# Paged key and value blocks in another order in SBUF, read by TensorE with a step of 128 bytes

## The chip, the cores and the metric

One core of one Trainium2 chip runs the program. The metric is the device time of one execution in microseconds. Three timed runs of the kernel before gave 5215.81, 5219.68 and 5222.65 us; their median is 5219.68 us.

## The reference

The program is one inference step of one decoder layer, for a prompt of 2048 tokens and for 8 samples that each have a cache of 8192 past tokens in pages of 128. The change touches only the compressed branch of the attention. There the raw keys and values are cut into blocks of 32 tokens, and each block becomes one vector per head:

```python
CMP_BLOCK, PAGE_SIZE, N_KV, HEAD_DIM = 32, 128, 2, 64

def compress(x_raw, pe, w):
    B, Tk = x_raw.shape[:2]
    xb = x_raw.reshape(B, Tk // CMP_BLOCK, CMP_BLOCK, N_KV, HEAD_DIM) + pe[:, None, :]
    return jnp.einsum('bnlgd,lde->bnge', xb, w)

# samples: the past comes out of a paged pool
past_kc = cc_l[page_table, :, 0].reshape(bs, -1, N_KV, HEAD_DIM)
past_vc = cc_l[page_table, :, 1].reshape(bs, -1, N_KV, HEAD_DIM)
k = rmsnorm(compress(kc_raw, pe[0], w[0]), k_norm_c)
v = compress(vc_raw, pe[1], w[1])
```

So for each block n the sum runs over the 32 tokens l of the block and the 64 features d. A page of 128 tokens holds 4 blocks. All other parts of the layer (projection, the three attention branches, the MLP, the gated embedding) are the same in both kernels.

## The kernel before

The program runs in stages with a barrier between them: `project` (input projection, short convolution), `compress`, `prompt_keys`, four times `prompt`, `sample`, `tail` (output projection, MLP). All matrices are float32. TensorE carries out a float32 matmul as two records in the trace, each with its own weight load, so 64 matmuls show as 128.

`compress` handles the 8 x 64 pages in 16 chunks of 32 pages (NPG). There are two buffers, `pg[0]` and `pg[1]`, of 32 KB per partition, used in turn. A page goes with one DMA from `cache_cmp` in HBM into its place in the buffer: 128 partitions (2 kv heads x 64 features), 1 KB each, which holds the 128 keys and the 128 values of the page. The page's number is read from the page table into a register first. `load_pages` (L387 to L399) is run by two queues, SP for pages 0 to 15 of a chunk and ACT for pages 16 to 31. For each chunk a queue waits until TensorE has used up the buffer (`s_done[b]`, L391), and then twice reads eight page numbers (L395) and issues eight DMAs (L398).

TensorE waits until all 32 pages of a chunk have landed (L469 to L470 wait for `s_pg[b]` and for the copy out of PSUM), and then runs `chunk` (L461 to L466): for keys and for values 32 matmuls, one for each token l of a block, which add up in one PSUM bank. The stationary operand is the 128x128 weight matrix of token l, `wc[:, kv, l]`; the moving operand is token l of all 128 blocks of the chunk, one column each. VectorE then copies the sums to `kcT` and `vcT` (L504, L505).

The order of the tokens within a page in the buffer is the matter of the change. In the kernel before the host lays a page out as (k or v, token l, block n), `[2, 32, 4]`, so `pg[b][:, :, kv, l]` is 32 runs (one per page) of 4 neighbouring floats, 16 bytes, and the runs lie 1 KB apart.

After the 16 chunks the same buffer `pg[0]` takes the prompt's own 2048 tokens in natural order (L431 to L433, two DMAs of 1 MB, views `kvp` with 8 KB in one piece per partition). The 17th call of `chunk` reads them with a step of 32 floats, `kvp[kv][:, l::CB]`, 64 columns each 128 bytes from the last. Then follow the norm of the keys (L445 to L523) and the transposes of the values (L489).

Of the kernel before, what the change touches and what calls it, by code (L numbers as in the profile page):

```python
# [28 lines left out]
SEQ = 2048  # L29
# [6 lines left out]
HD = 64  # L36
# [4 lines left out]
PAGE = 128  # L41
NPAGE = PAST // PAGE
CB = 32
BANDW = 1024
LINEW = 1152
NCP = SEQ // CB
# [70 lines left out]
def ds(a, n):  # L117
    return bass.ds(a, n)
# [228 lines left out]
def compress(nc, d, t):  # L347


    NPG = 32  # L350
    plain = t["plain"]
    with ExitStack() as ctx:
        sb = lambda n, s, dt=F32: ctx.enter_context(nc.sbuf_tensor(n, s, dt))
        pb = lambda n, s: ctx.enter_context(nc.psum_tensor(n, s, F32))
        sem = ctx.enter_context(semaphores(nc, "cp_"))
        wc = sb("w_cmp_sb", [128, 2, CB, 128])
        pe_t = sb("cmp_pe_sb", [128, 2, CB])
        cvec = sb("pe_compressed", [128, 2])
        gk = sb("k_norm_cmp", [128, 1])
        pg = [sb(f"pages{b}", [128, NPG, 2, CB, 4]) for b in range(2)]  # L360
        ptab = sb("page_table_sb", [1, NB * NPAGE], I32)
        kcT, vcT = t["kcT"], sb("vcT", [128, NCP + NCS])
        cps = [pb(f"ps_cmp{b}", [128, 512]) for b in range(2)]
# [3 lines left out]
        cmask = sb("cmask", [128, BANDW])  # L367
        lps = pb("ps_line", [NH, 3, 512])
        line_parts = ((0, 512), (512, 512), (1024, 128))
        sq = pg[0][:, 0:2].rearrange("p a b c d -> p (a b c d)")  # L370
        rt = pg[0][:, 2:4].rearrange("p a b c d -> p (a b c d)")
        kvp = [pg[0][:, 16 * kv:16 * kv + 16].rearrange("p a b c d -> p (a b c d)")[:, 0:SEQ] for kv in range(2)]
        s_z, s_w, s_c, s_cv, s_cvd, s_pr, s_sq, s_sum, s_rt, s_rc, s_kn, s_tr, s_te = (sem(n) for n in (
            "weights_cleared", "weights_loaded", "consts_loaded", "pe_summed", "pe_copied",
            "prompt_loaded", "squared", "squares_summed", "root", "reciprocal", "k_normed", "v_transposed", "v_copied"))
# [1 line left out]
        s_pg, s_done, s_ev = ([sem(f"{n}{b}") for b in range(2)] for n in ("pages", "chunk_summed", "chunk_copied"))  # L377
# [9 lines left out]
        def load_pages(eng, side):  # L387

            with eng.Fori(0, NCH // 2) as i:
                for b in range(2):  # L390
                    eng.wait_ge(s_done[b], ONE + i)  # L391
                    plain(eng)
                    with eng.Fori(0, HALF // AT_ONCE) as j:
                        base = j * AT_ONCE + HALF * side
                        pages = [eng.value_load(ptab[0:1, ds(i * (2 * NPG) + (base + (NPG * b + x)), 1)], min_val=0,  # L395
                                                max_val=d["cache_cmp"].shape[0] - 1) for x in range(AT_ONCE)]
                        for x, page in enumerate(pages):
                            eng.dma_start(pg[b][:, ds(base + x, 1)].rearrange("p a k l n -> p (a k l n)"),  # L398
                                          d["cache_cmp"][ds(page, 1)].rearrange("a p n -> (a p) n")).then_inc(s_pg[b], 16)  # L399

        with nc.Block() as block:
            @block.gpsimd
            def _(pool):
                own = Own(pool, ONE)
                for kv in range(2):
                    own(pool.memset(wc[:, kv], 0.0), s_z, 2)
                pool.dma_start(relb[:], d["rel_bias"]).then_inc(s_ri, 16)
                pool.dma_start(oneh[:], d["onehot"]).then_inc(s_ri, 16)
                pool.dma_start(cmask[:], d["cmask"]).then_inc(s_cm, 16)
                pool.wait_ge(s_line, 3)  # L410
                pool.dma_start(d["line"], line[:]).then_inc(s_st, 16)
                pool.wait_ge(s_st, 16)
                every = bass.AP(tensor=d["line"].tensor, offset=0, ap=[[0, 128], [1, NH * LINEW]])
                pool.dma_start(d["skew"], every).then_inc(s_st, 16)
                pool.wait_ge(s_st, 32)

                src = bass.AP(tensor=d["skew"].tensor, offset=128,
                              ap=[[NH * LINEW - 1, 128], [LINEW, NH], [1, BANDW]])
                pool.dma_start(t["band"][:], src).then_inc(s_band, 16)

            @block.sync
            def _(sp):
                for a, b in ((pe_t, "cmp_pe"), (gk, "k_norm_cmp"), (ptab, "page_table")):
                    sp.dma_start(a[:], d[b]).then_inc(s_c, 16)
                sp.wait_ge(s_z, ONE + 2)
                for g in range(2):
                    for kv in range(2):
                        sp.dma_start(wc[64 * g:64 * g + 64, kv, :, 64 * g:64 * g + 64], d["w_cmp"][kv]).then_inc(s_w, 16)
                sp.wait_ge(s_c, ONE + 48)
                load_pages(sp, 0)  # L430
                sp.wait_ge(s_done[0], ONE + NCH // 2)  # L431
                for kv in range(2):
                    sp.dma_start(kvp[kv], d["kvT"][kv, :, 0:SEQ]).then_inc(s_pr, 16)  # L433

            @block.scalar
            def _(act):
                act.wait_ge(s_c, ONE + 48)
                load_pages(act, 1)
                for i, (a, n) in enumerate(pieces):
                    if i:  # L440
                        act.wait_ge(s_kn, ONE + i)
                    else:
                        act.wait_ge(s_ev[0], ONE + NCH // 2 + 1)
                        act.wait_ge(s_ev[1], ONE + NCH // 2)
                    act.activation(sq[:, 0:n], kcT[:, a:a + n], ACT.Square).then_inc(s_sq, 1)  # L445
                    act.wait_ge(s_sum, ONE + i + 1)
                    act.activation(rt[:, 0:n], sps[:, 0:n], ACT.Sqrt, bias=t["eps"][:]).then_inc(s_rt, 1)

            @block.tensor
            def _(pe):  # L450
                pe.wait_ge(s_ri, 32)
                for i, (a, n) in enumerate(line_parts):
                    pe.matmul(lps[:, i, 0:n], relb[:], oneh[:, a:a + n], start=True, stop=True).then_inc(s_lm, 1)
                pe.wait_ge(s_w, ONE + 64)
                pe.wait_ge(s_c, ONE + 48)
                for kv in range(2):
                    for l in range(CB):
                        mm = pe.matmul(sps[:, kv:kv + 1], wc[:, kv, l], pe_t[:, kv, l:l + 1], start=(l == 0), stop=(l == CB - 1))
                mm.then_inc(s_cv, 1)

                def chunk(b, n, tokens):  # L461
                    for kv in range(2):
                        for l in range(CB):
                            mm = pe.matmul(cps[b][:, 128 * kv:128 * kv + n], wc[:, kv, l], tokens(kv, l), start=(l == 0),  # L464
                                           stop=(l == CB - 1))
                    mm.then_inc(s_done[b], 1)  # L466
                with pe.Fori(0, NCH // 2) as i:
                    for b in range(2):
                        pe.wait_ge(s_pg[b], ONE + 16 * NPG * (i + 1))  # L469
                        pe.wait_ge(s_ev[b], ONE + i)  # L470
                        chunk(b, 128, lambda kv, l: pg[b][:, :, kv, l])
                pe.wait_ge(s_pr, ONE + 32)
                pe.wait_ge(s_ev[0], ONE + NCH // 2)
                chunk(0, NCP, lambda kv, l: kvp[kv][:, l::CB])
                for i, (a, n) in enumerate(pieces):
                    pe.wait_ge(s_sq, ONE + i + 1)
                    if i:
                        pe.wait_ge(s_rt, ONE + i)
                    else:
                        pe.wait_ge(s_cvd, ONE + 1)  # L480
                    pe.matmul(sps[:, 0:n], t["ones_hd"][:], sq[:, 0:n], start=True, stop=True).then_inc(s_sum, 1)

                for q in range(5):
                    if q:
                        pe.wait_ge(s_te, ONE + q)
                    if q < 4:
                        for j in range(4):
                            a = NCP + 512 * q + 128 * j
                            mm = pe.transpose(tps[:, j], vcT[:, a:a + 128], t["ident"][:])  # L489
                    else:  # L490
                        mm = pe.transpose(tps[0:NCP, 0], vcT[:, 0:NCP], t["ident"][:])
                    mm.then_inc(s_tr, 1)
# [1168 lines left out]
def lay_out(x):  # L1661

    a = {k: np.asarray(v) for k, v in x.items()}
    A = np.ascontiguousarray
# [12 lines left out]
    r = {"xT": tok(a["x_prompt"], a["x_sample"], 8), "pT": tok(a["p_prompt"], a["p_sample"], 2)}  # L1677
# [9 lines left out]
    r["state_conv"] = A(a["state_conv"][0].reshape(NB, 2, 4, 128).transpose(3, 2, 1, 0))  # L1687
    r["rel_bias"] = a["rel_bias"]

    r["cache_cmp"] = A(a["cache_cmp_kv"][0].reshape(-1, 4, CB, 2, 2, HD).transpose(0, 4, 5, 3, 2, 1).reshape(-1, 128, 2 * PAGE))  # L1690
    r["page_table"] = A(a["page_table"].reshape(1, -1))
    r["w_cmp"] = A(a["w_cmp"][0].transpose(0, 2, 1, 3))
    r["cmp_pe"] = A(np.concatenate([a["cmp_pe"][0].transpose(2, 0, 1)] * 2))
# [46 lines left out]
```

## Time and profile before

| what | value |
|---|---|
| median of three timed runs | 5219.68 us |
| the profiled execution's own time | 5222.65 us |
| its span in the trace | 5219.9 us |
| TensorE matmul busy | 4702.5 us, 90% of the span |
| TensorE weight loads busy | 4011.8 us, 77% |
| VectorE, ScalarE, GpSimd busy | 1181.9, 867.4, 203.8 us |
| mean granted TensorE clock | 0.929 of full speed |
| matmuls of the `chunk` calls (L464) | 2176 records, 279.1 us busy |

The span is the time from the first to the last instruction. A share of busy time is a mean over stages that have different limits, so the stage that the change touches is read by itself. The `chunk` calls run from 879 to 1232 us of the span.

### The profile page before, as it was taken

What the parts mean: (1) busy time and instruction counts of PE and PEld (TensorE: products, weight loads), DVE (VectorE), ACT (ScalarE), POOL (GpSimd) and SP (SyncE); (2) the same over time, 40 slices, a digit from 0 to 9 for tenths busy, and PEclk for the clock granted to TensorE, in tenths of its full rate; (3) what the DMA queues carried; (4) which work ended last, traced back from release to release, by engine and by line L of the source; (5) the groups of instructions that cost most, each with busy time, mean ns of one, the idle gap of its engine ahead of it and who ended that gap; (6) DMA issues with size and microseconds to landing.
All of it is one profiled execution on the core that took longest, in us unless ns stands there. A gap on an engine that the chain in (4) does not pass through costs nothing. (4 is left out here: it accounts for less than half of the span.)

```text
span 5219.9 us, 69054 instructions
## 1 busy us (share of the span) xinstructions
PE 4702.5 (90%) x24624; PEld 4011.8 (77%) x24624; DVE 1181.9 (23%) x2834; ACT 867.4 (17%) x1552; POOL 203.8 (4%) x200
## 2 busy tenths in 40 slices
PE   7898895775889899899926999999999999999999
PEld 6787785774667777677726888888888888888888
DVE  3334331003444443443300100021001100021001
ACT  0001100000444444444400100010001100010000
POOL 0000000000221110111000000000000000000000
PEclk9999996886889899999955999999999999999999
DMA  3011006662000000000022232223222232222221
GB/s 144 9 36 45 11 18 180 196 199 89 17 15 13 11 9 8 11 7 6 5 60 99 69 109 77 73 89 109 74 76 83 80 109 77 73 89 77 74 75 65
DMA packets 222450, 348.01 MB, mean 67 GB/s; under 512 B 49347, under 2 KB 149500, under 8 KB 221349
## 3 DMA queue, kind: packets, MB, share of 16 engines
q1 hardware_dynamic: 170700, 295.96, 17.6%
q10 hardware_dynamic: 50105, 39.60, 2.6%
q0 software_dynamic: 1440, 9.62, 0.5%
q8 instruction: 141, 2.31, 0.2%
q14 instruction: 64, 0.52, 0.0%
HBM read 313.28 MB, written 36.56 MB: 67 GB/s over the span
## 5 line engine op out<-in xcount | busy, mean ns | idle before, releaser
L1475 PE MATMUL ps_t<-h_normed,w_ring 128*128 128x257 f32 x5120 | 1116.6, 379 | 1.4
L1475 PEld LDWEIGHTS ps_t<-h_normed,w_ring 128*128 128x128 f32 x5120 | 964.4, 189 | 152.3 <-DVE h_normed L1565 10.0
L1453 PE MATMUL ps_t<-ff,w_ring 128*128 128x257 f32 x4096 | 889.1, 379 | 2.8 <-ACT ff L1543 2.8
L1453 PEld LDWEIGHTS ps_t<-ff,w_ring 128*128 128x128 f32 x4096 | 772.8, 189 | 119.0 <-ACT ff L1543 4.4
L246 PE MATMUL ps_z<-a_chunk,w_in_sb 128*128 128x257 f32 x2816 | 624.2, 383 | 50.1 <-DVE a_chunk L284 31.7
L246 PEld LDWEIGHTS ps_z<-a_chunk,w_in_sb 128*128 128x128 f32 x2816 | 537.3, 191 | 133.0 <-DVE a_chunk L284 33.0
L842 ACT ACTIVATE PT_pr<-ps_p 128x512 f32<-128x512 f32 (+1 forms) x576 | 312.1, 543 | 534.1 <-PE ps_p L747 494.5
L464 PE MATMUL ps_cmp<-pages,w_cmp_sb 128*128 128x128 f32 (+1 forms) x2176 | 279.1, 297 | 82.0 <-DMA pages<-in_cache_cmp 82.0
L464 PEld LDWEIGHTS ps_cmp<-pages,w_cmp_sb 128*128 128x128 f32 x2176 | 276.2, 212 | 84.7 <-DMA pages<-in_cache_cmp 84.7
L731 PE MATMUL ps_s<-ks_pr,q_sel_pr 128*128 128x512 f32 (+2 forms) x832 | 319.9, 510 | 16.8 <-DVE chunk_max_pr L952 16.8
L772 PE MATMUL ps_o<-vs_pr,PT_pr 128*128 128x64 f32 x2560 | 320.2, 269 | 0.0
L772 PEld LDWEIGHTS ps_o<-vs_pr,PT_pr 128*128 128x128 f32 x2560 | 310.7, 192 | 0.0
L1570 DVE TENSOR_TENSOR ff<-ff 128x514 f32<-128x514 f32 x128 | 89.0, 695 | 793.9 <-ACT ff L1543 793.9
L1453 PE MATMUL ps_t<-mix_chunk,w_ring 128*128 128x257 f32 x1024 | 226.0, 383 | 24.5 <-DMA w_ring<-in_w_tail 22.4
L1453 PEld LDWEIGHTS ps_t<-mix_chunk,w_ring 128*128 128x128 f32 x1024 | 195.0, 191 | 55.3 <-issue 22.6
L1531 ACT ACTIVATE h_square<-h 128x514 f32<-128x514 f32 x64 | 40.4, 632 | 1131.1 <-PE ps_hs L1446 840.0
L1573 DVE TENSOR_TENSOR h<-ps_t,h 128x514 f32<-128x514 f32 x32 | 22.2, 694 | 866.8 <-PE ps_t L1453 866.8
L731 PEld LDWEIGHTS ps_s<-ks_pr,q_sel_pr 128*128 128x128 f32 x832 | 138.2, 191 | 98.8 <-issue 74.8
L1543 ACT ACTIVATE ff<-ps_t 128x514 f32<-128x514 f32 x128 | 76.8, 600 | 814.7 <-PE ps_t L1475 814.7
L747 PEld LDWEIGHTS ps_p<-ident,S_sel_pr 128*128 128x128 f32 x1280 | 155.0, 150 | 61.9 <-issue 61.8
L747 PE MATMUL ps_p<-ident,S_sel_pr 128*128 128x128 f32 x1280 | 194.0, 274 | 6.4 <-ACT S_sel_pr L833 6.3
L772 PE MATMUL ps_o<-vw_pr,PT_pr 128*128 (+1 forms) x1216 | 179.4, 290 | 0.0
(249 smaller groups left out, 3377.3 us busy)
## 6 DMA issues: line engine op xcount, KB each, us to landing
w_ring<-in_w_tail SPq DMA_DIRECT2D x328, 512.0 KB, 3.5
pages<-in_cache_cmp ACTq DMA_DIRECT2D x256, 128.0 KB, 2.6
pages<-in_cache_cmp SPq DMA_DIRECT2D x256, 128.0 KB, 3.3
w_in_sb<-in_w_in SPq DMA_DIRECT2D x22, 512.0 KB
x_chunk<-in_xT SPq DMA_DIRECT2D x4, 2056.0 KB
mix_chunk<-scratch_mixT SPq DMA_DIRECT2D x4, 2056.0 KB
x_chunk_t<-in_xT SPq DMA_DIRECT2D x4, 2056.0 KB
out_yT<-h SPq DMA_DIRECT2D x32, 257.0 KB
```

The source lines that it names most:

```text
L246: mm = pe.matmul(o, wg[:, k] if name == "g" else win[:, m, k], aT[:, k, h * HF:(h + 1) * HF], start=(k == 0), stop=(k == KT - 1))
L464: mm = pe.matmul(cps[b][:, 128 * kv:128 * kv + n], wc[:, kv, l], tokens(kv, l), start=(l == 0), stop=(l == CB - 1))
L731: mm = pe.matmul(sp_[k % 3][:, 0:n], q(r), keys, start=True, stop=True)
L747: mm = pe.transpose(tp_[q % 2][:, y], buf(j, 512 * gi + 128 * y, 128), t["ident"][:])
L772: mm = pe.matmul(O[BR[kind]][:, h], PT[:, q % 4, y], v, start=(gi == 0 and y == 0), stop=(gi == n - 1 and y == groups(j)[gi] - 1))
L842: act.activation(PT[0:rows, q % 4, 0:n], tp_[q % 2][0:rows, 0:n], ACT.Copy).then_inc(s_pte, 1)
L1453: mm = pe.matmul(zp[zi][:, hh, 0:HF], w[:, i], src[:, k, hh * HF:(hh + 1) * HF], start=(first and i == 0), stop=(final and i == len(ks) - ...
L1475: mm = pe.matmul(zp[(m + 1) % 3][:, hh, 0:HF], w[:, k], a[:, k, hh * HF:(hh + 1) * HF], start=(k == 0), stop=(k == KT - 1), skip_group_che ...
L1531: act.activation(sq[:, k % 2], h[:, k], ACT.Square).then_inc(s_sq, 1)
L1543: act.activation(W(ff[:, m]), V(zp[(m + 1) % 3]), ACT.Relu).then_inc(s_ut, 1)
L1570: own(dve.tensor_tensor(ff[:, m], ff[:, m], ff[:, m], ALU.mult), s_f, FT)
L1573: own(dve.tensor_tensor(W(h[:, m]), V(zp[m % 3]), W(h[:, m]), ALU.add), s_h2, KT)
```

## The change

The order of a page in SBUF and in HBM becomes (k or v, token), `[2, 128]`, the natural order of the tokens. `cache_cmp` is laid out that way by the host. Token l of the four blocks of a page is then `pg[b][:, 0:np_, kv, l::CB]`: four floats that lie 128 bytes apart, and the next page's four 1 KB after the first. The prompt's tokens are put into the same form, 16 pieces of 512 bytes per partition, and read by the same expression. Sizes, buffers, waits and the number of instructions stay.

```diff
-        pg = [sb(f"pages{b}", [128, NPG, 2, CB, 4]) for b in range(2)]
+        pg = [sb(f"pages{b}", [128, NPG, 2, PAGE]) for b in range(2)]
...
-        kvp = [pg[0][:, 16 * kv:16 * kv + 16].rearrange("p a b c d -> p (a b c d)")[:, 0:SEQ] for kv in range(2)]
...
-                            eng.dma_start(pg[b][:, ds(base + x, 1)].rearrange("p a k l n -> p (a k l n)"),
-                                          d["cache_cmp"][ds(page, 1)].rearrange("a p n -> (a p) n")).then_inc(s_pg[b], 16)
+                            eng.dma_start(pg[b][:, ds(base + x, 1)].rearrange("p a k n -> p (a k) n"),
+                                          d["cache_cmp"][ds(page, 1)].rearrange("a p k n -> (a p) k n")).then_inc(s_pg[b], 16)
...
-                    sp.dma_start(kvp[kv], d["kvT"][kv, :, 0:SEQ]).then_inc(s_pr, 16)
+                    sp.dma_start(pg[0][:, 0:SEQ // PAGE, kv, :],
+                                 d["kvT"][kv, :, 0:SEQ].rearrange("p (a n) -> p a n", n=PAGE)).then_inc(s_pr, 16)
...
-                def chunk(b, n, tokens):
+                def chunk(b, np_):
                     for kv in range(2):
                         for l in range(CB):
-                            mm = pe.matmul(cps[b][:, 128 * kv:128 * kv + n], wc[:, kv, l], tokens(kv, l), start=(l == 0),
-                                           stop=(l == CB - 1))
+                            mm = pe.matmul(cps[b][:, 128 * kv:128 * kv + 4 * np_], wc[:, kv, l],
+                                           pg[b][:, 0:np_, kv, l::CB], start=(l == 0), stop=(l == CB - 1))
...
-                        chunk(b, 128, lambda kv, l: pg[b][:, :, kv, l])
+                        chunk(b, NPG)
...
-                chunk(0, NCP, lambda kv, l: kvp[kv][:, l::CB])
+                chunk(0, SEQ // PAGE)
...
-    r["cache_cmp"] = A(a["cache_cmp_kv"][0].reshape(-1, 4, CB, 2, 2, HD).transpose(0, 4, 5, 3, 2, 1).reshape(-1, 128, 2 * PAGE))
+    r["cache_cmp"] = A(a["cache_cmp_kv"][0].transpose(0, 3, 4, 2, 1).reshape(-1, 128, 2, PAGE))
```

No engine's row of instructions changes its order or its length. On the SP queue, at the end of the page loads, there stood before (x is the number of equal rows; 128x256 is partitions x elements of a page):

```order
L398 DMA pages<-in_cache_cmp 128x256
L393 REGISTER_ALU
L393 COMPARE_AND_BRANCH
L389 REGISTER_ALU
L389 COMPARE_AND_BRANCH
L433 DMA pages<-out_kvT 128x2048 x2
L401 UNCONDITIONAL_BRANCH
```

and with the change, where the same lines have a number one lower:

```order
L397 DMA pages<-in_cache_cmp 128x256
L392 REGISTER_ALU
L392 COMPARE_AND_BRANCH
L388 REGISTER_ALU
L388 COMPARE_AND_BRANCH
L432 DMA pages<-out_kvT 128x16x128 x2
L400 UNCONDITIONAL_BRANCH
```

A page's DMA is one run of 256 floats per partition in both; only the two DMAs of the prompt are cut into 16 runs of 128 floats per partition.

## Rows read from the trace of the kernel before

**Rows 1.** The page, part 2: 40 slices of 130.5 us; tenths busy, clock, DMA, GB/s

```profile
PE   7898895775889899899926999999999999999999
PEclk9999996886889899999955999999999999999999
DMA  3011006662000000000022232223222232222221
```

**Rows 2.** Windows: length, busy time (instructions) by engine, granted clock, DMA share, GB/s

```profile
core 0: us, PE busy (x) PEld busy (x) DVE busy (x) ACT busy (x) POOL busy (x), PEclk, DMA share, GB/s
879.00:1232.00 353.00, 279.09 (x2176) 276.24 (x2176) 19.31 (x42) 0.07 (x1) 0.00 (x0) 0.87 0.58 177
1232.00:1300.00 68.00, 16.13 (x42) 8.29 (x43) 29.71 (x41) 5.76 (x10) 7.30 (x5) 0.52 0.23 64
```

**Rows 3.** Waits, 820 to 1270 us: who waited for whom, us, times, longest

```profile
DVE kcT_sb L504 <- PE ps_cmp L464: 342.1, 17, 28.8
PE ps_cmp L464 <- DMA pages<-in_cache_cmp: 82.0, 15, 12.1
```

**Rows 4.** Groups by form, 820 to 1235 us: count, busy us, mean ns, idle before

```profile
L464 PEld LDWEIGHTS ps_cmp<-pages,w_cmp_sb 128*128 128x128 f32 x2176 | 276.2, 212 | 84.7 <-DMA pages<-in_cache_cmp 84.7
L464 PE MATMUL ps_cmp<-pages,w_cmp_sb 128*128 128x128 f32 x2048 | 264.8, 298 | 82.0 <-DMA pages<-in_cache_cmp 82.0
L464 PE MATMUL ps_cmp<-pages,w_cmp_sb 128*128 128x64 f32 x128 | 14.4, 289 | 0.0
```

**Rows 5.** Timeline of TensorE by chunk: start, length, what, idle before

```profile
879.22 30.94 PE L464 MATMUL ps_cmp<-pages,w_cmp_sb 128*128 128x128 f32 x256 [8.88 <-DMA pages<-in_cache_cmp]
922.23 17.30 PE L464 MATMUL ps_cmp<-pages,w_cmp_sb 128*128 128x128 f32 x128 [12.07 <-DMA pages<-in_cache_cmp]
942.07 15.98 PE L464 MATMUL ps_cmp<-pages,w_cmp_sb 128*128 128x128 f32 x128 [2.54 <-DMA pages<-in_cache_cmp]
...
986.18 16.10 PE L464 MATMUL ps_cmp<-pages,w_cmp_sb 128*128 128x128 f32 x128 [4.55 <-DMA pages<-in_cache_cmp]
1007.54 17.31 PE L464 MATMUL ps_cmp<-pages,w_cmp_sb 128*128 128x128 f32 x128 [5.26 <-DMA pages<-in_cache_cmp]
1028.15 17.24 PE L464 MATMUL ps_cmp<-pages,w_cmp_sb 128*128 128x128 f32 x128 [3.30 <-DMA pages<-in_cache_cmp]
1050.61 16.30 PE L464 MATMUL ps_cmp<-pages,w_cmp_sb 128*128 128x128 f32 x128 [5.22 <-DMA pages<-in_cache_cmp]
...
1179.09 16.89 PE L464 MATMUL ps_cmp<-pages,w_cmp_sb 128*128 128x128 f32 x128 [4.27 <-DMA pages<-in_cache_cmp]
1200.91 30.47 PE L464 MATMUL ps_cmp<-pages,w_cmp_sb 128*128 128x128 f32 x256 [4.93 <-DMA pages<-in_cache_cmp]
```

**Rows 6.** Timeline of the SP queue, 982.5 to 1003.5 and 1190 to 1200 us

```profile
988.98 14.43 SPq L398 DMA_DIRECT2D pages<-in_cache_cmp  x15
...
1198.17 0.83 SPq L433 DMA_DIRECT2D pages<-out_kvT  x2
```

**Rows 7.** Timeline of small windows: matmuls and weight loads of three forms

```profile
1204.76 0.61 PE L464 MATMUL ps_cmp<-pages,w_cmp_sb 128*128 128x128 f32 x4
1204.87 0.42 PEld L464 LDWEIGHTS ps_cmp<-pages,w_cmp_sb 128*128 128x128 f32 x3
...
1219.81 1.41 PE L464 MATMUL ps_cmp<-pages,w_cmp_sb 128*128 128x64 f32 x11
1219.84 1.31 PEld L464 LDWEIGHTS ps_cmp<-pages,w_cmp_sb 128*128 128x128 f32 x11
...
1392.28 0.50 PE L772 MATMUL ps_o<-vw_pr,PT_pr 128*128 128x64 f32 x3
1392.33 0.30 PEld L772 LDWEIGHTS ps_o<-vw_pr,PT_pr 128*128 128x128 f32 x2
```

**Rows 8.** The same view where a series of 64-column matmuls begins

```profile
1216.93 0.60 PE L464 MATMUL ps_cmp<-pages,w_cmp_sb 128*128 128x64 f32 x4
1217.03 0.40 PE L464 MATMUL ps_cmp<-pages,w_cmp_sb 128*128 128x64 f32 x2
...
1392.22 0.22 PE L772 MATMUL ps_o<-vw_pr,PT_pr 128*128 128x64 f32 x1
```

**Rows 9.** Lines L464 and L772, short windows: ns min/median/max, first and last start

```profile
L464 PE MATMUL ps_cmp<-pages,w_cmp_sb x127: 287/290/295, 1217.0 to 1231.1; 128*128 128x64 f32 x127
...
L772 PE MATMUL ps_o<-vw_pr,PT_pr x16: 222/275/275, 1390.0 to 1392.9; 128*128 128x64 f32 x16
```

More of the change, by code:

```diff
@@ L369, in compress @@
         line_parts = ((0, 512), (512, 512), (1024, 128))
-        sq = pg[0][:, 0:2].rearrange("p a b c d -> p (a b c d)")
-        rt = pg[0][:, 2:4].rearrange("p a b c d -> p (a b c d)")
-        kvp = [pg[0][:, 16 * kv:16 * kv + 16].rearrange("p a b c d -> p (a b c d)")[:, 0:SEQ] for kv in range(2)]
+        sq = pg[0][:, 0:2, :, :].rearrange("p a b c -> p (a b c)")
+        rt = pg[0][:, 2:4, :, :].rearrange("p a b c -> p (a b c)")
         s_z, s_w, s_c, s_cv, s_cvd, s_pr, s_sq, s_sum, s_rt, s_rc, s_kn, s_tr, s_te = (sem(n) for n in (
```

## The prediction

> **What bounds the kernel now.** I read the page's slices first, to place the stage. TensorE is busy nearly everywhere, except where `compress` runs (slices 6 to 9), and there the DMA row is at its highest and the granted clock falls to between 0.6 and 0.8 [rows 1]. The window of the `chunk` calls has 279 us of matmul in 353 us, at a mean clock of 0.87 [rows 2]. The waits name what fills the rest: TensorE waited 82.0 us, in 15 pieces, for pages, while VectorE waited only for TensorE [rows 3].
>
> The timeline by chunk shows how the two meet [rows 5]. A chunk takes 16 to 17.3 us, then TensorE idles 2.5 to 5.3 us, and the starts from 1007.54 to 1200.91 lie (1200.91 - 1007.54) / 9 = 21.5 us apart. Each buffer goes round a loop: TensorE ends a chunk, the queues load the buffer again, TensorE starts on it. The chunk from 986.18 ended at 1002.28 and the next in that buffer began at 1028.15, 25.9 us later; 1024.85 to 1050.61 is 25.8. The first, 895.9 (14.3 us before the first row ends) to 922.23, is 26.3. I call this L = 26.0 us. Two buffers share the loop, so the period is (L + P) / 2, P being a chunk's time: (26.0 + 16.7) / 2 = 21.4, as seen. L is mostly issue: in the load that follows the end at 981.6 an SP queue needs until 988.98 for its first DMA and until 1003.4 for its fifteenth of sixteen [rows 6], some 21.5 to 22 us for a chunk, and about 4 us later TensorE starts. So a longer P is paid at half its size until P reaches L, and fully from there. A shorter P gives nothing, as the queue alone needs 21.5.
>
> **What the change adds.** Instructions, waits and page DMAs are the same. What differs is how TensorE fetches the moving operand: 128 floats in groups of four neighbours before, 128 floats each 128 bytes or more from the last after. The kernel before holds one series of this kind, the prompt's 64-column matmuls, and the same shape without a step in the attention, so the price is read there.
>
> At a first look it is nothing: 128 records took 14.4 us [rows 4], 0.112 us each, just like a 128-column record of the other chunks (14.3 us for 128, at full clock). But the weight loads set that pace; the 11 loads from 1219.84 and the 11 matmuls beside them both go at 0.112 us [rows 7]. A 64-column matmul has slack beneath it, a 128-column one has none: its record starts 0.11 us before the next load, which is one whole period [rows 7].
>
> How much of the slack is used shows in three rows:
> - In a steady series a record opens and waits for its weights. Without a step it waits 0.05 us (1392.28 to 1392.33), with it 0.03 us (1219.81 to 1219.84) [rows 7]. So the fetch of 64 columns takes 0.112 - 0.03 = 0.08 us instead of 0.06.
> - Where a series begins there is no such wait. Two neighbours without a step start 0.06 us apart (1392.22 and 1392.28), two with the step 0.10 us (1216.93 and 1217.03) [rows 7, 8].
> - A record with the step lasts 290 ns, not 275, though it has waited 0.02 us less [rows 9]; that is 0.035 us more than 0.055, or 0.09 us.
>
> For 64 columns this is 0.08 to 0.10 us, and it can't be over 0.112, or the pace would show it. For 128 columns it doubles: 0.16 to 0.20, at most 0.22 us, against 0.11 now. I take 0.198 (twice 0.10, less the few ns that don't grow with columns), since the first pair is the only one measured without a wait.
>
> The pace of a record is then set by the fetch, 0.198 us, and no longer by the weight load, 0.112 us, and P = 128 x 0.198 = 25.3 us.
>
> The sum: chunks 0 and 1 stand back to back from 879.22, then seven loops of L + P follow, so the last page chunk ends at 879.22 + 0.5 + 9P + 7L, where 0.5 us is for the half-speed clock at the start. With 25.3 and 26.0 that is 879.7 + 227.7 + 182.0 = 1289.4 us. Before, it ended within the last row of the timeline, 14.4 us (the prompt's chunk [rows 4]) before 1231.4, at 1217.0 [rows 5]. The difference is +72 us. TensorE now idles about 0.4 us a period, so I count no half-speed phases in P; a phase would add little, since at half speed a record without the step would take 2 x 0.11 us, hardly more than 0.198.
>
> The Trainium skill, SBUF — State Buffer, Specifications (TRN2), says that SBUF is read in lines of 16 bytes, that full bandwidth needs two or more hits in a line, and that each step to a new line costs extra. The trace agrees, with 0.10 against 0.06 us. The old order has four hits a line and the new one a single hit, so by the rule every one of the 2048 records pays; by the cover of the weight loads alone none would and the sum would be 0. The rows, with +72 us, side with the rule.
>
> **Edits that cost nothing.** The prompt's chunk keeps its 64 columns with the same step, so its 14.3 us stay under the weight loads; only if the page jumps made the stream longer than 0.112 us would it grow, by the same share as above. The prompt's two DMAs become 2 x 128 x 16 = 4096 runs of 512 bytes. They are issued right after the last even chunk (1198.17 before [rows 6]) and needed one chunk later, a cover of 25 us instead of 19. A chunk of pages, 4096 runs of 1 KB, lands within 26 us, most of it issue, which two DMAs don't have; so 0 to 1 us, and I take 0. What follows, 1232 to 1300, is a chain of norms at half clock with little TensorE in it [rows 2], and moves as a whole.
>
> Against the profiled execution's own time, 5222.65 us, this is 5294.7; that run is 3 us above the median of the runs, 5219.68, and from the median it is 5292 us. The own range of this case, 0.190 to 0.208 us a record, is P = 24.3 to 26.6 and 5284 to 5308 us.
>
> **Rivals.**
> - *The step doubles the stream* (0.20). For it: 0.112 us per 64 columns is not excluded, and reading ahead during the 0.03 us wait would make the steady rows look better than they are. Against it: the first pair, 0.10. Then a record takes 2 x 0.109 = 0.218, P = 27.9 is above L, TensorE alone sets the pace, and the end is at 879.7 + 16 x 27.9 = 1326.1: +109, 5329 us. The extreme, 0.222 us, is +117 or 5337.
> - *The smaller price* (0.26). The steady rows are right, 0.08 per 64 columns: 0.164, P = 21.0, end at 879.7 + 189.0 + 182.0 = 1250.7: +34, 5254 us. Or the slow fetch comes only from the weight load that runs beside it: then 88 columns pass in the load's 0.112 us, the 40 that are left stream at full rate, 0.035 us, a record takes 0.147, P = 18.8. The queue's 21.5 us then bind in part, and I get +16 to +20, 5236 to 5240 us.
> - *No price: the weight load still covers it* (0.09), the case that ends on the other side. The place is the fetch of one record; it decides at 0.112 us. The 14.4 us of the prompt's chunk speak for it, and the new pattern isn't the measured one: groups of four with a 1 KB pitch may fall better on the memory than 64 equal steps. Against it: the slack is already half used at 64 columns. Then P stays and the time is 5220 us, within 0.2% (10 us, about what a measurement of this kernel tells from no change).
> - *Faster through the clock* (0.03). The half-speed phases cost a chunk 2.4 us (16.7 against 14.3). If fuller use of TensorE ended them with records that still take 0.118 us, P would be 15.1. But the queue's 21.5 us hold the period, as now; at best the early chunks gain, some 13 us in all, 5207 us. And a shorter P makes the idle gaps longer, while the clock falls even after a gap of 2.5 us.
>
> **How the numbers follow.** My forecast has 0.42, so the cases sum to 1. All but the last two are slower by more than 0.2%: 0.88; within 0.2% 0.09; faster 0.03. The range runs from 5240, the low end of the smaller price, to 5338, the extreme of the doubled stream, and leaves out about 0.2.
>
> **What would show it.** In the profile after, the 128-column records of L464 should start 0.19 to 0.21 us apart and the chunks last 24 to 27 us, with idle gaps of under 1.5 us and a granted clock near 1.0 in the window; L stays 26 us and the 64-column records 0.112 us. PE's wait for pages falls from 82.0 to some 15 us, 9 of it ahead of the first chunk. VectorE's wait at L504 grows by about 72 us. I am wrong if the records keep 0.112 us, if L changes, or if time appears outside 879 to 1310 us.

## The result, and the profile after

The changed kernel takes 5333.95 us (median of 4 timed runs, 5327.94 to 5337.42) against 5217.75 us (4 runs, 5214.65 to 5222.65) for the kernel before: a ratio of 1.0221, 95% interval 1.0208 to 1.0233. It is 116 us slower. The time lies in the predicted range (5240 to 5338), but the likeliest case said 5292 us, with 5284 to 5308 us as its own range, and missed. The rival "the step doubles the stream", with 5329 us and a chance of 0.20, is what happened.

The page of the changed kernel, with the busy engines and the slices (the first answers to the table of before, the rest to [rows 1]; the slices are 133.3 us each here):

```profile
span 5330.7 us, 69054 instructions
PE 4885.4 (92%) x24624; PEld 4169.7 (78%) x24624; DVE 1182.2 (22%) x2834; ACT 866.9 (16%) x1552; POOL 203.6 (4%) x200
...
PE   7898896999588989989964899999999999999999
...
PEclk9999996999688999999975899999999999999999
DMA  3001006444100000000012232223222232222221
```

The same number of instructions, but TensorE is busy 183 us longer. In slices 7 to 9 (counted from 0, 933 to 1333 us) it is now at 9, its clock too, and the DMA engines are at 4, where they had stood at 6 in slices 6 to 8 before: the loads used to be waited for, and now they wait.

The stage in windows (columns: length, busy time and instructions by engine, granted clock, DMA share, GB/s), the waits, and the groups by form, which answer to [rows 2], [rows 3] and [rows 4]:

```profile
879.00:1350.00 471.00, 466.52 (x2178) 437.22 (x2178) 19.65 (x43) 1.32 (x2) 0.00 (x0) 0.99 0.44 134
...
DVE kcT_sb L504 <- PE ps_cmp L464: 456.7, 17, 38.9
...
L464 PE MATMUL ps_cmp<-pages,w_cmp_sb 128*128 128x128 f32 x2048 | 450.8, 397 | 10.4 <-DMA pages<-in_cache_cmp 10.4
L464 PEld LDWEIGHTS ps_cmp<-pages,w_cmp_sb 128*128 128x128 f32 x2176 | 436.9, 206 | 38.6 <-DMA pages<-in_cache_cmp 10.5
L464 PE MATMUL ps_cmp<-pages,w_cmp_sb 128*128 128x64 f32 x128 | 14.6, 290 | 0.0
```

2048 records take 450.8 us, 0.220 us each, and the only wait for pages left is the one ahead of the first chunk, 10.4 us in place of 82.0. The prompt's 64-column records still take 14.6 us, as against 14.4.

The timeline of TensorE, which answers to [rows 5] (start, length, what, idle before), has one row where there were 15:

```profile
881.07 465.21 PE L464 MATMUL ps_cmp<-pages,w_cmp_sb 128*128 128x128 f32 x2176 [10.45 <-DMA pages<-in_cache_cmp]
1347.51 1.31 PE L481 MATMUL ps_cmp_sum<-pages,ones_hd 128*128 128x512 f32 x2 [1.23 <-ACT pages L445]
```

The whole difference is in this row. It is 465.2 us long; before, the calls of `chunk` ran from 879.22 to 1231.38, 352.2 us [rows 5]. That is 113 us more, against 110.8 us between the two spans and 116 us between the medians. The stage began 1.9 us later and what follows was 4 us shorter, both within what single runs differ by.

### The profile page after: what moved, and what is told of

The parts are those of the page before. It is cut to its first block and busy times, and to the rows that moved or that the text cites. A ratio compares the mean times of both kernels' runs of the same rounds, so it can differ in the third digit from the quotient of the medians.

```text
span 5330.7 us, 69054 instructions
## 1 busy us (share of the span) xinstructions
PE 4885.4 (92%) x24624; PEld 4169.7 (78%) x24624; DVE 1182.2 (22%) x2834; ACT 866.9 (16%) x1552; POOL 203.6 (4%) x200
## 5 line engine op out<-in xcount | busy, mean ns | idle before, releaser
L464 PE MATMUL ps_cmp<-pages,w_cmp_sb 128*128 128x128 f32 (+1 forms) x2176 | 465.2, 391 | 10.4 <-DMA pages<-in_cache_cmp 10.4
L464 PEld LDWEIGHTS ps_cmp<-pages,w_cmp_sb 128*128 128x128 f32 x2176 | 436.9, 206 | 38.6 <-DMA pages<-in_cache_cmp 10.5
L772 PE MATMUL ps_o<-vs_pr,PT_pr 128*128 128x64 f32 x2560 | 321.0, 269 | 0.0
L772 PEld LDWEIGHTS ps_o<-vs_pr,PT_pr 128*128 128x128 f32 x2560 | 311.6, 192 | 0.0
L1573 DVE TENSOR_TENSOR h<-ps_t,h 128x514 f32<-128x514 f32 x32 | 22.2, 694 | 866.8 <-PE ps_t L1453 866.8
L772 PE MATMUL ps_o<-vw_pr,PT_pr 128*128 (+1 forms) x1216 | 177.9, 288 | 0.0
```

Source lines behind the costliest of these rows:

```text
L464: mm = pe.matmul(cps[b][:, 128 * kv:128 * kv + 4 * np_], wc[:, kv, l], pg[b][:, 0:np_, kv, l::CB], start=(l == 0), stop=(l == CB - 1))
L772: mm = pe.matmul(O[BR[kind]][:, h], PT[:, q % 4, y], v, start=(gi == 0 and y == 0), stop=(gi == n - 1 and y == groups(j)[gi] - 1))
```

## The experiments

All are compared with the kernel before, run on the same chip beside them. Six of them have an interval (the first four and the two with three queues); the others were timed once and are read by their traces.

**The page's new place, with the old way of reading.** In the page chunks four neighbouring floats are read. By an oversight the edit also holds for the prompt's chunk, other than the expectation says; its sums are wrong too, and its reads are neighbours as well.

```diff
-                                           pg[b][:, 0:np_, kv, l::CB], start=(l == 0), stop=(l == CB - 1))
+                                           pg[b][:, 0:np_, kv, 4 * l:4 * l + 4], start=(l == 0), stop=(l == CB - 1))
```

> The changed kernel, its page layout and all its DMAs, but the page chunks read four neighbouring floats of each page (4l to 4l+3) in place of four with the step, so the sums are over other tokens; the prompt's chunk is as changed. Theory 1 (the step of the moving operand is the whole cause): records of 128 columns 0.112 us apart, chunks of 16 to 17.3 us, idle gaps and half-speed phases back, time within 0.2% of the kernel before, 5218 us. Theory 2 (the new order of the page or the prompt's 512-byte pieces slow the loads or their landing): time stays above 5260 us.

Measured: 5222.01 us against 5224.07 us, ratio 0.9993 (0.9983 to 1.0003). The gaps and the pace are back, here in its groups by form:

```profile
L464 PE MATMUL ps_cmp<-pages,w_cmp_sb 128*128 128x128 f32 x2048 | 261.6, 296 | 85.6 <-DMA pages<-in_cache_cmp 85.6
...
L464 PE MATMUL ps_cmp<-pages,w_cmp_sb 128*128 128x64 f32 x128 | 14.4, 275 | 0.0
```

The layout and both kinds of DMA cost nothing. The last row is a gift of the oversight: in the same place, the prompt's 64-column records last 275 ns when they read neighbours and 290 ns with the step, while the series takes 14.4 to 14.6 us either way.

**The old place, with the new way of reading.** Only the page chunks' operand of the kernel before is changed.

```diff
-                        chunk(b, 128, lambda kv, l: pg[b][:, :, kv, l])
+                        chunk(b, 128, lambda kv, l: pg[b][:, :, kv].rearrange("p a l n -> p a (l n)")[:, :, l::CB])
```

> The kernel before, with only the page chunks' moving operand read with the step of 32 floats (four per page, pages 1 KB apart), so the sums are over other tokens; layout, DMAs and the prompt's chunk as before. Theory 1: all of the loss, records 0.220 us apart, 5334 us (5325 to 5340). Theory 2: within 0.2% of the kernel before.

Measured: 5335.48 us, ratio 1.0210 (1.0193 to 1.0227), and the same 450.8 us in 2048 records as in the changed kernel. The step of the moving operand is the whole cause.

**Half of the matmuls with the step.**

```diff
-                                           pg[b][:, 0:np_, kv, l::CB], start=(l == 0), stop=(l == CB - 1))
+                                           pg[b][:, 0:np_, kv, l::CB] if l % 2 or np_ < NPG else pg[b][:, 0:np_, kv, 4 * l:4 * l + 4],
+                                           start=(l == 0), stop=(l == CB - 1))
```

> The changed kernel, where the matmuls of even tokens l read four neighbouring floats (4l to 4l+3, other tokens than asked) and those of odd l read with the step. P is 64 x 0.112 + 64 x 0.220 = 21.2 us. If the loop of two buffers sets the period, (L + P) / 2 = 23.6 us with L = 26.0: the end of the page chunks at 879.7 + 9 x 21.2 + 7 x 26.0 = 1252.5 us, +35, so 5253 us (5245 to 5262). If every us of P were paid in full: 16 x (21.2 - 16.7) = +72, 5290 us. If P were free until L = 26 us: 5218 us.

Measured: 5266.96 us against 5224.07 us, which is 43 us between the medians; the ratio is 1.0075 (1.0058 to 1.0092), so +39 us (30 to 48). That is neither of the two rivals, and a little over the loop's +35; the time itself lies 5 us above the stated range, as the kernel before beside it took 5224 us and not 5218. Its timeline of TensorE:

```profile
929.98 43.43 PE L464 MATMUL ps_cmp<-pages,w_cmp_sb 128*128 128x128 f32 x256 [4.42 <-DMA pages<-in_cache_cmp]
978.23 43.34 PE L464 MATMUL ps_cmp<-pages,w_cmp_sb 128*128 128x128 f32 x256 [4.82 <-DMA pages<-in_cache_cmp]
1025.96 24.33 PE L464 MATMUL ps_cmp<-pages,w_cmp_sb 128*128 128x128 f32 x141 [4.38 <-DMA pages<-in_cache_cmp]
```

Two chunks stand back to back and then TensorE waits 4 to 5 us. The second chunk of a pair runs at full clock and takes the expected 21.2 us, so the first takes 43.43 - 21.2 = 22.2 us: the clock fell in each gap (the stage has a mean of 0.94), and the first chunk pays 1 us for it. From one pair to the next are 978.23 - 929.98 = 48.25 us, which leaves L = 48.25 - 22.2 = 26.0 us. Eight pairs with 1 us each make the few us that the expectation lacked. The loop with L = 26 stands.

**Only the prompt's chunk in the new form.**

```diff
-                    sp.dma_start(kvp[kv], d["kvT"][kv, :, 0:SEQ]).then_inc(s_pr, 16)
+                    sp.dma_start(pg[0].rearrange("p a k l n -> p a k (l n)")[:, 0:SEQ // PAGE, kv, :],
+                                 d["kvT"][kv, :, 0:SEQ].rearrange("p (a n) -> p a n", n=PAGE)).then_inc(s_pr, 16)
...
-                chunk(0, NCP, lambda kv, l: kvp[kv][:, l::CB])
+                chunk(0, NCP, lambda kv, l: pg[0].rearrange("p a k l n -> p a k (l n)")[:, 0:SEQ // PAGE, kv, l::CB])
```

> The kernel before, with only the prompt's own chunk in the new form: two DMAs of 16 x 128 floats per partition, and the 64 columns read in groups of four with the pages 1 KB apart. Theory 1: 0 to 1 us for the DMAs (their landing is covered by a chunk of 16 us here, less cover than in the changed kernel) and 0.113 in place of 0.1115 us a record, under 1 us in all: same time, 5218 us. Theory 2: the 512-byte pieces land late, and TensorE waits for them some us ahead of the 17th chunk.

Measured: 5223.45 us, ratio 0.9997 (0.9987 to 1.0006). The SP queue and TensorE in its timeline:

```profile
1199.63 3.67 SPq L433 DMA_DIRECT2D pages<-out_kvT  x2
...
1202.18 30.47 PE L465 MATMUL ps_cmp<-pages,w_cmp_sb 128*128 128x128 f32 x256 [4.80 <-DMA pages<-in_cache_cmp]
```

The two DMAs with 16 pieces per partition keep the queue for 3.67 us instead of 0.83 [rows 6], but the chunk of 16 us and the prompt's chunk after it run without a gap, 30.47 us as before [rows 5].

**Other steps and runs.** Four kernels change only which four floats of a page the page chunks read (other tokens than asked; the prompt's chunk is as changed). Only the operand of the page chunks is shown, one line for each kernel:

```python
pg[b][:, :, kv, 4 * (l % 30):4 * (l % 30) + 8:2]                                  # step of 8 bytes
pg[b][:, :, kv, 4 * (l % 28):4 * (l % 28) + 16:4]                                 # step of 16 bytes
pg[b][:, :, kv].rearrange("p a (h r) -> p a h r", h=2)[:, :, :, 2 * l:2 * l + 2]  # two pairs
pg[b][:, :, kv, 3 * l:3 * l + 4]                                                  # run of 4, any start
```

> The changed kernel, where the page chunks read four floats of each page with a step of 2 floats, starting at a multiple of 16 bytes (other tokens than asked); the prompt's chunk as changed. Line theory (what costs is each new 16-byte line, 1.67 ns at the least, while a column costs 0.83): two columns a line, 64 lines x 1.67 = 0.107, so records 0.112 us apart and 5222 us. Rival (any step between columns costs): 0.22 us and 5334 us.

> The same with a step of 4 floats: four neighbouring 16-byte lines a page, one column each. Line theory: 128 lines x 1.67 + 6 = 0.220 us a record and 5334 us. Rival (it is the distance of 128 bytes, by which the columns fall on the same part of the memory): well under 0.22, 0.112 to 0.16 us, 5222 to 5255 us.

> The same with two pairs of neighbouring floats a page, the pairs 256 bytes apart. Line theory: 64 lines x 1.67 = 0.107, records 0.112 us apart, 5222 us. Rival (every break in the run costs, whatever stands in a line): between 0.12 and 0.17 us a record, 5225 to 5260 us.

> The changed kernel, where the page chunks read four neighbouring floats of each page, starting at float 3l (other tokens than asked), so that three runs of four cross from one 16-byte line into the next: 56 to 64 lines for 128 columns. Line theory: 64 x 1.67 = 0.107, under the weight load: records 0.112 us apart, 5222 us. Rival (a run that isn't aligned costs): over 0.12 us a record.

Measured, one timed execution each: 5223.4, 5330.1, 5216.3 and 5226.2 us, against 5218.0 for the kernel before beside the first three and a median of 5223.2 beside the fourth. Small windows of their timelines, in this order:

```profile
1209.81 2.40 PE L464 MATMUL ps_cmp<-pages,w_cmp_sb 128*128 128x128 f32 x20
...
1209.61 2.58 PE L464 MATMUL ps_cmp<-pages,w_cmp_sb 128*128 128x128 f32 x11
...
1209.82 2.40 PE L464 MATMUL ps_cmp<-pages,w_cmp_sb 128*128 128x128 f32 x20
...
1214.73 7.50 PE L464 MATMUL ps_cmp<-pages,w_cmp_sb 128*128 128x128 f32 x61
```

The pace is the length less one record, divided by the records less one: (2.40 - 0.28) / 19 = 0.112 us for the step of 8 bytes, (2.58 - 0.40) / 10 = 0.218 for 16 bytes, 0.112 for the pairs, and (7.50 - 0.29) / 60 = 0.120 for the run with any start. So it is not the distance: 16 bytes cost what 128 do, and a jump of 256 bytes between pairs costs nothing. What counts is how many columns lie in one line of 16 bytes: with four or two, 0.112; with one, 0.220. The fourth kernel missed its 0.112, and the record starts at full clock tell why: where the four floats fall 2 + 2 into two lines the median is 0.113 to 0.115 us, where they fall 3 + 1 or 1 + 3 it is 0.125 to 0.128. The line with a single column is the one that costs, even when its neighbour is fuller.

The 0.112 us is also the pace of the weight loads, so by itself it is only an upper limit for the fetch. The length of a record (ns, min/median/max) tells a little more; here it is for the kernel before, the step of 8 bytes and the pairs:

```profile
L464 PE MATMUL ps_cmp<-pages,w_cmp_sb x92: 275/275/275, 1205.8 to 1215.9; 128*128 128x128 f32 x92
...
L464 PE MATMUL ps_cmp<-pages,w_cmp_sb x87: 270/272/277, 1205.8 to 1215.4; 128*128 128x128 f32 x87
...
L464 PE MATMUL ps_cmp<-pages,w_cmp_sb x87: 269/272/275, 1204.8 to 1214.4; 128*128 128x128 f32 x87
```

The slow fetch of the prompt's 64 columns, though covered, had lengthened its records from 275 to 290 ns. With two columns in a line nothing of the kind shows: 272 ns, against 275 with four.

**80 columns.** All matmuls of a page chunk but the first of each sum take 20 of the 32 pages.

```diff
-                            mm = pe.matmul(cps[b][:, 128 * kv:128 * kv + 4 * np_], wc[:, kv, l],
-                                           pg[b][:, 0:np_, kv, l::CB], start=(l == 0), stop=(l == CB - 1))
+                            n = 20 if l and np_ == NPG else np_
+                            mm = pe.matmul(cps[b][:, 128 * kv:128 * kv + 4 * n], wc[:, kv, l],
+                                           pg[b][:, 0:n, kv, l::CB], start=(l == 0), stop=(l == CB - 1))
```

> The changed kernel, where all matmuls of a page chunk but those of token 0 take the first 20 pages only, 80 columns (the sums of the other 12 pages lack 31 tokens). It tells what rate per column stood behind the 64-column rows of the kernel before. Full doubling (6 + 1.67 a column): 0.140 us a record. The rate of the first pair of the prompt's chunk, which the prediction took (0.10 per 64): 0.125. The rate of its steady rows (0.08 per 64): the weight load covers it, 0.112. P is 17.9, 16.0 or 14.3 us, the time about 5232, 5222 or 5220 us.

Measured: 5335.1 us in one timed execution, far from all three. Its window has the cause:

```profile
884.00:1340.00 456.00, 456.00 (x2140) 456.00 (x2139) 18.83 (x40) 0.00 (x0) 0.00 (x0) 0.50 0.43 135
```

TensorE never stopped, yet the granted clock stayed at 0.50 (1.2 GHz) to the end of the stage. The weight load then takes 456.00 / 2140 = 0.213 us and hides any fetch, so the run says nothing about the rate per column beyond 0.213 us as an upper limit. It was a failed experiment, and a second thing by the way: a chunk of shorter matmuls cost as much as the step.

**Four widths.** The same question, with most records left wide so that the clock would go up.

```diff
-                            mm = pe.matmul(cps[b][:, 128 * kv:128 * kv + 4 * np_], wc[:, kv, l],
-                                           pg[b][:, 0:np_, kv, l::CB], start=(l == 0), stop=(l == CB - 1))
+                            n = (32, 24, 20, 16)[l // 8] if kv and np_ == NPG else np_
+                            mm = pe.matmul(cps[b][:, 128 * kv:128 * kv + 4 * n], wc[:, kv, l],
+                                           pg[b][:, 0:n, kv, l::CB], start=(l == 0), stop=(l == CB - 1))
```

> The changed kernel, where the values' matmuls of a page chunk take fewer pages with growing token: 128 columns for tokens 0 to 7, then 96, 80 and 64 columns for eight tokens each (the sums lack those tokens for the other pages). TensorE's clock should go up here as in the changed kernel, since three quarters of the keys' and values' columns stay. Read from the start-to-start times of each width at full clock. Full doubling (6 ns + 1.67 a column): 0.220, 0.166, 0.140, 0.113 us. The rate of the pair that the prediction took (0.10 us per 64): 0.150 and 0.125 for 96 and 80 columns. The rate of the steady rows (0.08 per 64): 0.125 and 0.112. P falls to about 25 us by the first, below L = 26, so the time is some 60 to 75 us above the kernel before.

Measured: 5287.5 us in one timed execution against 5219.1, +68, and a mean clock of 0.97 in the stage. Small windows within one width each, from one chunk, then where three chunks begin:

```profile
1009.63 2.60 PE L465 MATMUL ps_cmp<-pages,w_cmp_sb 128*128 128x128 f32 x11
1024.31 2.34 PE L465 MATMUL ps_cmp<-pages,w_cmp_sb 128*128 128x96 f32 x13
1026.95 2.14 PE L465 MATMUL ps_cmp<-pages,w_cmp_sb 128*128 128x80 f32 x14
1029.17 1.88 PE L465 MATMUL ps_cmp<-pages,w_cmp_sb 128*128 128x64 f32 x15
...
981.77 24.50 PE L465 MATMUL ps_cmp<-pages,w_cmp_sb 128*128 128x128 f32 x128 [0.94 <-DMA pages<-in_cache_cmp]
1006.50 24.55 PE L465 MATMUL ps_cmp<-pages,w_cmp_sb 128*128 128x128 f32 x128 [0.23 <-DMA pages<-in_cache_cmp]
1032.62 27.58 PE L465 MATMUL ps_cmp<-pages,w_cmp_sb 128*128 128x128 f32 x142 [1.58 <-DMA pages<-in_cache_cmp]
```

Their records last 0.40, 0.34, 0.32 and 0.29 us, so the paces are (2.60 - 0.40) / 10 = 0.220, (2.34 - 0.34) / 12 = 0.167, (2.14 - 0.32) / 13 = 0.140 and (1.88 - 0.29) / 14 = 0.114 us. The full doubling said 0.220, 0.166, 0.140 and 0.113; the rate that the prediction took said 0.150 for 96 and 0.125 for 80 columns. So the fetch takes 1.67 ns a column and a few ns more, and at 64 columns it meets the weight load almost exactly. The 64-column rows of the kernel before had next to no slack left.

**A third queue for the loads.** The GpSimd queue takes 8 pages of a chunk and SP and ACT 12 each, in the kernel before and in the changed one. The core of the edit, with a second pair of semaphores for the GpSimd loads:

```diff
-        def load_pages(eng, side):
+        def load_pages(eng, first, groups, AT_ONCE, landed):
...
+                load_pages(pool, 24, 2, 4, s_pq)
...
-                load_pages(sp, 0)
+                load_pages(sp, 0, 2, 6, s_pg)
...
-                load_pages(act, 1)
+                load_pages(act, 12, 2, 6, s_pg)
...
-                        pe.wait_ge(s_pg[b], ONE + 16 * NPG * (i + 1))
+                        pe.wait_ge(s_pg[b], ONE + 16 * 24 * (i + 1))
+                        pe.wait_ge(s_pq[b], 16 * 8 * (i + 1))
```

> The kernel before, where the GpSimd queue loads 8 of the 32 pages of a chunk (two groups of 4) and SP and ACT 12 each (two groups of 6) in place of 16. If issue is most of L: a queue needs 12/16 of 21.5 = 16.1 us, L falls to about 20 us, P is 14.5 to 16, the period 17.5 us in place of 21.5: -64 us, 5158 us (5140 to 5185). If the DMA engines' transfer is most of L, or the GpSimd queue issues slower than 2 us a page: within 0.5% of the kernel before, or slower.

> The changed kernel with the same three queues. TensorE alone sets the period there (28.2 us a chunk), so faster loads give nothing: within 0.2% of the changed kernel, 5334 us (5325 to 5340), and the distance to the kernel with three queues and the old order grows from 116 to some 175 us. Rival (L still has a share in the period of the changed kernel): 20 us or more faster than 5334.

Measured: with the old order 5178.39 us, ratio 0.9918 (0.9902 to 0.9935) to the kernel before, so -43 us; with the new order 5341.36 us, ratio 1.0224 (1.0207 to 1.0241), the same ratio as the changed kernel with two queues (the time is 1 us above the stated range, and the kernel before beside it 5 us above that of the first runs). TensorE's timeline of the first, with the old order:

```profile
956.82 31.05 PE L466 MATMUL ps_cmp<-pages,w_cmp_sb 128*128 128x128 f32 x256 [6.25 <-DMA pages<-in_cache_cmp]
994.29 5.96 PE L466 MATMUL ps_cmp<-pages,w_cmp_sb 128*128 128x128 f32 x31 [6.42 <-DMA pages<-in_cache_cmp]
```

A pair of chunks now takes 994.29 - 956.82 = 37.5 us instead of 43. Of its 31.05 us of work the second chunk, at full clock, takes 14.3, which leaves 16.7 for the first and L = 37.5 - 16.7 = 20.8 us. L fell about as expected, but the first chunk of each pair did not get shorter, since the clock still fell in a gap of 6 us; the expected -64 us asked for 15. The median is within the stated range (5140 to 5185). This version leaves nothing out and is 0.8% faster than the kernel before. The new order can't use it: with TensorE as the bound, faster loads give nothing, and the distance between the orders grows to 163 us (175 expected).

## Why the prediction was right, and where it missed

- **The place and the kind of the cost: right.** Nothing but the fetch of the moving operand changed the time. The two swaps (new place with old reading, ratio 0.9993; old place with new reading, 1.0210) show it from both sides.
- **The loop of two buffers, (L + P) / 2 with L = 26: right.** The half-stepped kernel (48.25 us from pair to pair) and the four widths (981.77 to 1032.62, 50.9 us for two chunks, is P = 24.5 and L = 26.4) bear it out, and three queues changed L by the share that was worked out.
- **The record's time: missed.** The step that failed is "I take 0.198 (twice 0.10, less the few ns that don't grow with columns)". It is 0.220 us, 11% more. Alone that would be small, but P went from 25.3 to 450.8 / 16 = 28.2 us and so past L = 26, where a chunk's time is no longer shared with the loop but paid in full: 16 x 28.2 = 451 us, +113, instead of +72. The rival had 0.218 and +109. That the time still lies in the stated range is owed to this rival, for whose sake the range ran up to 5338 us; 5334 is near its end.
- **Why the rows misled.** The prediction read the fetch from the start of one record to the start of the next load (0.08) and between the first two records (0.10), and took the time that a record waits for its weights as time without fetching. The widths show that the fetch of 64 columns lasts 0.113 us. The wait of 0.03 us that the trace shows ahead of a 64-column record is therefore no idle time of the fetch; it goes on reading ahead there. The first pair was no clean measurement either. In the changed kernel the same series begins with starts 0.11 us apart (1331.68, 1331.79 and the next at 1331.90), where the kernel before had 0.10:

```profile
1331.68 0.52 PE L464 MATMUL ps_cmp<-pages,w_cmp_sb 128*128 128x64 f32 x3
...
1331.79 0.52 PE L464 MATMUL ps_cmp<-pages,w_cmp_sb 128*128 128x64 f32 x3
...
1331.90 0.40 PE L464 MATMUL ps_cmp<-pages,w_cmp_sb 128*128 128x64 f32 x2
```

What differs is the chunk ahead: in the changed kernel it reads single columns itself; in the kernel before it read four neighbours, and so may have left time to fetch part of the first record early. That this is how waits and fetches overlap is argued from these numbers, and no run shows the fetch by itself. The hint was in the prediction's own rival, and the bound of 0.112 us was the better reading: a series whose pace equals its cover tells only the upper limit.
- **The rule on lines: right.** The Trainium skill, SBUF — State Buffer, Specifications (TRN2), asks for two or more hits in a 16-byte line. The trace agrees in both directions, with 0.112 us for two columns a line and 0.220 us for one. A price for each new line by itself, which the prediction quoted with it, shows in no run: with two columns a line the records read 64 lines in place of 32, at the same 0.112 us.
- **Edits at no cost: right.** The prompt's chunk went from 14.4 to 14.6 us, its 512-byte pieces were covered (ratio 0.9997).
- **The clock: right.** 0.99 in the stage, in place of 0.87. TensorE's wait for pages fell to 10.4 us where I had said some 15, and VectorE's at L504 grew by 114.6 us where I had said 72, by the same missed term. There was no idle gap after the first chunk.
- **The signs of being wrong.** One of them came true by the letter: time was to appear only between 879 and 1310 us, and the `chunk` calls now run to 1346 us. The added time does lie in the stage that was meant, which grew by the missed term; what follows the stage did not get longer.

## What to carry to other kernels

Lay out a float32 moving operand so that at least two columns that follow each other stand in each 16-byte line; a step of 8 bytes within the line and a jump of 256 bytes between pairs cost nothing here, while single columns doubled a matmul's time. The weight load of 0.112 us hid the slow fetch of 64 columns (0.113 us) and only half of that of 128 (0.220 us), so a narrow matmul that looks free with a stride is no proof for a wide one: measure the width in question, or take the pace as an upper bound and put that in the sum. Where two buffers go round a loop, look at how close the compute time is to the load's round trip, because past that point each added us costs twice as much.

## What the runs showed of the hardware

- **The slow fetch doesn't depend on TensorE's clock.** Two windows of the changed kernel, at granted clocks of 0.50 and 1.00, then one of the kernel before at 0.50:

```profile
881.46 2.81 PE L464 MATMUL ps_cmp<-pages,w_cmp_sb 128*128 128x128 f32 x12
...
885.63 2.60 PE L464 MATMUL ps_cmp<-pages,w_cmp_sb 128*128 128x128 f32 x11
...
879.59 3.62 PE L464 MATMUL ps_cmp<-pages,w_cmp_sb 128*128 128x128 f32 x16
```

The paces are (2.81 - 0.40) / 11 = 0.219 us and (2.60 - 0.40) / 10 = 0.220 us. With four neighbours at half clock it is (3.62 - 0.42) / 15 = 0.213 us, so there single columns in a line are almost free; the price comes with the full clock.
- **A stage without a gap can stay at half clock.** The 80-column kernel ran from 884 to 1340 us at 0.50 with TensorE always busy, while the changed kernel, which differs in the width of the matmuls, went to 1.00 after 884 us. What makes the difference was not tried.
- **A DMA with 16 pieces per partition holds its queue longer.** Two such issues took 3.67 us in the kernel with only the prompt's chunk in the new form and 2.68 us in the changed kernel, where two with one piece took 0.83; in both it was covered.
